# Eight-core decoder trunk: new orders for the first transfers, for the end of attention and for the last tile, and spare products of ones on TensorE

**Trace summary.** How to read it: one execution, slowest core, us unless ns; L and a number is a source line. 1 busy time by engine, 2 the same in 40 slices (tenths; PEclk the granted TensorE clock), 3 DMA queues, 4 the chain that set the end, 5 groups by cost and what they waited for, 6 DMA issues and landing times.

```text
span 3081.2 us, 45337 instructions; the slowest of 8 cores (3062.6 to 3081.2 us)
## 1 busy us (share of the span) xinstructions
PE 2956.8 (96%) x16749; PEld 1439.7 (47%) x16749; DVE 2026.0 (66%) x2222; ACT 1631.6 (53%) x2636; POOL 614.3 (20%) x507
## 2 busy tenths in 40 slices
PE   6999879999999999999999999999999987999997
PEld 3666534444444444444444444444466653444443
DVE  3455568749758888659658695685645556875963
ACT  4455575446534554446546644565456557544652
POOL 0000004304300014304300242242000000430430
PEclk9999999999999999999999999999999999999999
DMA  5211014534544654434453544445221101444463
GB/s 145 42 22 32 15 27 76 86 65 77 85 79 69 101 92 77 85 67 81 79 86 62 88 77 80 72 76 86 42 42 22 32 15 31 77 82 69 80 133 93
DMA packets 50904, 211.42 MB, mean 69 GB/s; under 512 B 5888, under 2 KB 6016, under 8 KB 49664
## 3 DMA queue, kind: packets, MB, share of 16 engines
q0 software_dynamic: 46080, 191.39, 36.6%
q1 hardware_dynamic: 3744, 15.03, 1.5%
q10 hardware_dynamic: 864, 2.10, 0.2%
HBM read 391.47 MB, written 8.39 MB: 130 GB/s over the span
## 4 chain that ended last, share of the span: by engine, by line
PE 87%; DVE 4%; ACT 4%; issue 2%; DMA 2%; DVEq 0%; ACTq 0%; SPq 0%; POOLq 0%
PE PS L641 39%; PE PS L675 20%; PE PS L736 9%; PE PS L745 6%; PE PS L836 3%; PE PS L617 2%; PE PS L784 2%; PE PS L875 2%; PE PS L767 1%; PE PS L706 1%; PE PS L601 1%; DVE TB L1430 1%; DMA X<-xT 1%; DVE TB L1491 1%; ACT SQ L1095 0%
## 5 line engine op out<-in xcount | busy, mean ns | idle before, releaser
L641 PE MATMUL PS<-XN,WB 128*128 128x512 bf16 x5632 | 1221.0, 379 | 8.5 <-DVE TB L1353 5.8
L641 PEld LDWEIGHTS PS<-XN,WB 128*128 128x128 bf16 x5632 | 551.0, 98 | 675.0 <-issue 12.7
L675 PE MATMUL PS<-BIG,WB 128*128 128x512 bf16 x2816 | 613.7, 379 | 0.0
L1353 DVE SCALAR_TENSOR_TENSOR TB<-PS,DWV,TB 128x1023 f32<-128x1023 f32 x352 | 450.6, 1280 | 197.8 <-ACT TB L1013 190.8
L1605 POOL TENSOR_TENSOR BIG<-TB 128x1024 bf16<-128x1024 f32 x176 | 435.9, 2477 | 683.1 <-ACT TB L988 617.2
L1356 DVE SCALAR_TENSOR_TENSOR TB<-PS,DWV,TB 128x1022 f32<-128x1022 f32 x352 | 451.0, 1281 | 37.5 <-DVE TB L1353 0.9
L675 PEld LDWEIGHTS PS<-BIG,WB 128*128 128x128 bf16 x2816 | 275.6, 98 | 332.2
L1013 ACT ACTIVATE TB<-PS,DWV 128x1024 f32<-128x1024 f32 (+1 forms) x352 | 390.1, 1108 | 0.1
L736 PE MATMUL PS<-XN,WB 128*128 128x512 bf16 x1536 | 369.7, 386 | 13.3 <-DVE XN L1269 4.7
L1319 DVE TENSOR_TENSOR TB<-TB 128x512 f32<-128x512 f32 x114 | 78.8, 691 | 269.9 <-ACT TB L973 269.7
L1011 ACT ACTIVATE TB<-PS,HC,DWV 128x1 f32<-128x1 f32 x352 | 104.3, 346 | 234.3 <-PE PS L641 229.3
(11 more groups left out here) (102 smaller groups left out, 2492.0 us busy)
## 6 DMA issues: line engine op xcount, KB each, us to landing
WB<-wup POOLq DMA_DIRECT2D x176, 512.0 KB, 5.2
WB<-wdn POOLq DMA_DIRECT2D x64, 704.0 KB, 6.6
WB<-wqkv POOLq DMA_DIRECT2D x24, 768.0 KB, 8.0
WB<-cwin POOLq DMA_DIRECT2D x16, 768.0 KB, 7.5
WB<-cwout POOLq DMA_DIRECT2D x16, 512.0 KB, 5.7
WB<-pwout POOLq DMA_DIRECT2D x16, 512.0 KB, 5.3
X<-xT SPq DMA_DIRECT2D x4, 1024.0 KB, 28.4
yT<-X SPq DMA_DIRECT2D x4, 1024.0 KB, 13.2
```

The costliest lines, as they stand in the source:

```text
L641: ins = e.matmul(PS[2 * s3 + tt], lhsT=WB[:, lo:lo + 128], rhs=XN[:, xo:xo + 512], start=(kc == 0), stop=(kc == 7))
L675: ins = e.matmul(PS[BK[("dn", l, t, m)]], lhsT=WB[:, lo:lo + 128], rhs=BIG[:, io:io + 512], start=(n == 0), stop=(n == 21))
L1353: e.scalar_tensor_tensor(out=TB[:, o + 1:o + 1024], in0=ps[:, 0:1023], scalar=DWV[:, dwo + 1:dwo + 2], in1=TB[:, o + 1:o + 1024], op0=ALU. ...
```

**Timings so far.**

| what | value |
|---|---|
| time, lowest of 3 runs | 3080.64 us |
| time, the other two runs | 3193.75 and 3210.59 us |
| profiled execution: its time | 3082.74 us |
| profiled execution: span of the slowest core | 3081.2 us |
| spans of the 8 cores | 3062.6 to 3081.2 us |
| mean granted clock of TensorE, by core | 0.992 to 0.996 |
| PE (TensorE) busy | 2956.8 us, 96% |
| DVE (VectorE) busy | 2026.0 us, 66% |
| ACT (ScalarE) busy | 1631.6 us, 53% |
| transfers | 211.42 MB written, 391.47 MB read from HBM |
| busy time of PE in 0 to 20, 20 to 40, 40 to 60 us | 4.4, 15.2, 16.9 us |
| busy time of PE in 340 to 400 us and 400 to 420 us | 49.7 of 60 and 14.0 of 20 us |

**Reference program.**

```python
def rms_norm(x, g):
    xf = x.astype(jnp.float32)
    y = xf * lax.rsqrt(jnp.mean(xf * xf, axis=-1, keepdims=True) + RMS_EPS)
    return (y * g.astype(jnp.float32)).astype(x.dtype)

def conv_ffn(x, w_up, w_dw, w_down):
    h = causal_depthwise_conv(x @ w_up, w_dw)
    g, u = jnp.split(h, 2, axis=-1)
    return (jax.nn.silu(g) * u) @ w_down

def reference(x, norm_g, ...):          # x (8, 2048, 1024) float32, D_FF = 2816
    for i in range(4):
        h = rms_norm(x, norm_g[i, 0])
        # i % 3: 0 dilated_attention_mixer, 1 short_conv_mixer, 2 pooling_mixer
        h = mixer(h, ...)
        x = x + rms_norm(h, norm_g[i, 1])
        h = conv_ffn(rms_norm(x, norm_g[i, 2]), ffn_w_up[i], ffn_w_dw[i], ffn_w_down[i])
        x = x + rms_norm(h, norm_g[i, 3])
    return x
```

**Change tried.** At the start, GpSimd holds weight block 0 back until chunks 4 and 5 of x's first tile have landed, block 1 until half of the second tile has, and block 2 until the other half has; before, block 0 went at once, block 1 waited for the whole first tile and block 2 for the whole second tile. SyncE issues the second tile when chunks 6 and 7 of the first are there, and tiles 3 and 4 only after weight block 1. While the first tile arrives, TensorE computes 20 products of ones with ones whose result nobody reads. In attention, projection units of passes 3, 4 and 10 are placed later among the score steps; the last `den`/`mix` pair, squares and sums at attention's end stand in another order, three more evictions (tile 1, row blocks 5 to 7) go from ScalarE to VectorE, and row blocks 4 and 5 of tile 3 join 6 and 7 inside the first up-projection unit. In the last layer, row blocks 5, 6 and 7 of the last tile are computed in two halves of 256 columns, first the left half of all three, and the norm, residual and store of the tile are done by half; the root of tile 2's norm moves to after the first of these half blocks.

```diff
--- before.py
+++ after.py
@@ -167,10 +167,14 @@
         out += tile(2)
         out += deal(tile(3), [(0, [("mask", 0)])])
     out += [("pj", 0, ("v", b)) for b in range(4)]
-    fill = {0: [(2, u) for u in per_pass(2)[6:]], 1: [(3, u) for u in per_pass(3)], 2: [(4, u) for u in per_pass(4)[:6]], 3: [(4, u) for u in per_pass(4)[6:]],
-            10: [(11, u) for u in per_pass(11)[:6]]}
-    for k in range(4, 10):
+    qk3, v3 = [(3, u) for u in per_pass(3)[:8]], [(3, u) for u in per_pass(3)[8:]]
+    four = [(4, u) for u in per_pass(4)]
+    fill = {0: [(2, u) for u in per_pass(2)[6:]], 1: qk3, 2: v3 + four[:4], 3: four[4:]}
+    for k in range(4, 9):
         fill[k] = [(k + 1, u) for u in per_pass(k + 1)]
+
+    fill[9] = [(10, u) for u in per_pass(10) if u[0] == "q"]
+    fill[10] = [(10, u) for u in per_pass(10) if u[0] == "v"] + [(11, u) for u in per_pass(11)[:6]]
     late = []
 
     def scores(k, j):
@@ -191,6 +195,8 @@
         n = 16 // per_step(ORDER[k][1])
         f = fill[k]
         at = [int((i + 0.5) * 2 * n / len(f)) for i in range(len(f))]
+        if k == 10:
+            at = [0, 1, 2, 3, 5, 7, 9, 11, 13, 15]
         for j in range(n):
             mixes = scores(k, j)
             todo.append((k, j))
@@ -247,13 +253,13 @@
     out += o(0, 3) + q1(0, 1) + pv(4) + o(0, 4) + q1(0, 2) + pj(("v", 3))
     out += o(0, 5) + q1(0, 3) + qk(6) + o(0, 6) + q1(0, 4) + pv(5)
     out += o(0, 7) + q1(0, 5) + qk(7) + [("den", k, 2)] + o(1, 0) + q1(0, 6, 7) + v(1, 0) + [("mix", k, 2)] + pv(6)
-    out += o(1, 1) + q1(1, 0) + p(0, 0) + pv(7) + o(1, 2) + q1(1, 1) + [("den", k, 3)] + p(0, 1) + [("first",)]
-
-    out += o(1, 3) + q1(1, 2) + [("mix", k, 3)] + squares(0, 0, 1)
-    out += o(1, 4) + q1(1, 3) + sums(0, 0, 1) + p(0, 2)
-    out += o(1, 5) + q1(1, 4) + squares(0, 2, 3) + p(0, 3)
-    out += o(1, 6) + q1(1, 5) + sums(0, 2, 3)
-    out += o(1, 7) + q1(1, 6) + squares(0, 4, 5)
+    out += o(1, 1) + q1(1, 0) + pv(7) + p(0, 0) + o(1, 2) + q1(1, 1) + p(0, 1) + [("first",)]
+
+    out += o(1, 3) + q1(1, 2) + p(0, 2)
+    out += o(1, 4) + q1(1, 3) + squares(0, 0, 1) + p(0, 3)
+    out += o(1, 5) + q1(1, 4) + sums(0, 0, 1) + [("den", k, 3), ("mix", k, 3)]
+    out += o(1, 6) + q1(1, 5) + squares(0, 2, 3)
+    out += o(1, 7) + sums(0, 2, 3) + q1(1, 6) + squares(0, 4, 5)
     out += o(2, 0) + q1(1, 7) + v(1, 1) + sums(0, 4, 5) + squares(0, 6, 7) + p(1, 0)
     out += o(2, 1) + sums(0, 6, 7) + v(2, 0) + q1(2, 0) + p(1, 1) + squares(1, 0, 1)
     out += o(2, 2) + q1(2, 1) + p(1, 2) + sums(1, 0, 1) + squares(1, 2, 3)
@@ -262,9 +268,14 @@
     out += o(2, 5) + q1(2, 4) + a(0, 1) + sums(1, 6, 7) + v(2, 1)
     out += o(2, 6) + q1(2, 5) + a(0, 2) + o(2, 7) + q1(2, 6) + a(0, 3)
     out += o(3, 0) + q1(2, 7) + v(1, 2) + a(1, 0)
-    for m in range(1, 6):
-        out += o(3, m) + q1(3, m - 1) + (a(1, m) if m < 4 else [])
+    for m in range(1, 4):
+        out += o(3, m) + q1(3, m - 1) + a(1, m)
     return out
+
+
+def by_vector(l, j, t, m):
+
+    return l % 3 == 0 and j == 1 and (t == 0 or (t, m) in ((1, 5), (1, 6), (1, 7)))
 
 
 def per_step(g):
@@ -390,9 +401,8 @@
                 d[h].pre(nl, nj, 2 - 2 * h, 0, 2, 6, (7, 7, 8, 8))
                 d[h].pre(nl, nj, 3 - 2 * h, 5, 2, 11, (12, 12, 13, 13))
             if h and nxt is None:
-                d[h].post(l, 3, 2, [(0, 14), (1, 14), (2, 15)], root=13)
-                for m in range(7):
-                    d[h].put(2 * m + 2 if m < 5 else m + 9, ("Q", l, 3, 3, m))
+                for m in range(5):
+                    d[h].put(2 * m + 2, ("Q", l, 3, 3, m))
             else:
                 d[h].post(l, 3, 2 * h, four(15, 15, 15, 15) if h and nxt == 2 else [(0, 15)], root=14)
             plan["up", l, h] = u[h].at
@@ -482,6 +492,10 @@
             o = 4096 * t + 512 * c
             return buf[:, o:o + 512 * n]
 
+        def half2(buf, k, x):
+
+            return flat(buf, 2 * k, 3, 2).rearrange("p (c s) -> p c s", c=2)[:, :, 256 * x:256 * x + 256]
+
         def arrival(c, t):
 
             return ("x0c%d" % c if t == 0 else "x1c%d" % (c // 2) if t == 1 else "xld%d" % t, "x")
@@ -582,6 +596,8 @@
                         sn[0] += 1
                         if k == (2, 3, 3):
                             bank = 4
+                        elif k == (3, 3, 2):
+                            bank = mm_bank(("m",) + k)
                         SN[k] = bank
                         take(bank, "act", ("rs",) + k)
                         w.wait_ge(*T.at("dve", ("ssb",) + k))
@@ -590,6 +606,10 @@
             def square_sum(l, j, t, c):
 
                 k = (l, j, t)
+                if k == (3, 3, 3):
+                    last_sum(c, 0)
+                    last_sum(c, 1)
+                    return
                 if c == 0:
                     if l % 3 == 0 and j < 3:
                         SN[k] = 4 + t % 2 if j == 0 else 5 + j
@@ -600,6 +620,26 @@
                 w.wait_ge(*T.at("act", ("sqo" if j % 2 else "sq", l, j, t, c)))
                 e.matmul(PS[SN[k]], lhsT=ONES[:, :], rhs=SB512[QB[(l, j, t, c)]], start=(c == 0), stop=(c == 7)).then_inc(
                     *T.up("pe", ("sqm", l, j, t, c), ("st",) + k))
+                if k == (0, 0, 0) and c % 2:
+
+                    spare(8 if c == 7 else 4)
+
+            def spare(n):
+
+                ones4 = ONES[:, :].unsqueeze(1).broadcast_to([128, 4, 128])
+                for _ in range(n):
+                    e.matmul(PS[2].rearrange("p (b x) -> p b x", b=4), lhsT=ONES[:, :], rhs=ones4, start=True, stop=True)
+
+            def last_sum(c, x):
+
+                k = (3, 3, 3)
+                if c == 0:
+                    take(6 + x, "act", ("rs",) + k + (x,))
+                u = k + (c,) if c < 5 else k + (c, x)
+                w.wait_ge(*T.at("act", ("sqo",) + u))
+                o = 256 * x if c < 5 else 0
+                e.matmul(PS[6 + x][:, 0:256], lhsT=ONES[:, :], rhs=SB512[QB[u]][:, o:o + 256], start=(c == 0), stop=(c == 7)).then_inc(
+                    *T.up("pe", ("sqm",) + u, ("st",) + k + (x,)))
 
             def out_tile(l, wname, nk, mpb, t, in_off, in_cs, it, order, plan):
                 for m in range(8):
@@ -642,20 +682,18 @@
                     if tt:
                         ins.then_inc(*T.up("pe", ("up", l, h, q), ("w", wn)))
                 first = l % 3 == 0 and h == 0
+                if first:
+
+                    for n, (q, tt) in enumerate(((0, 0), (1, 0), (0, 1), (1, 1))):
+                        tile(q, tt)
+                        BK[("pr", l, 3, 4 + n)] = 7
+                        attn_out(l, 3, 4 + n)
+                        square_sum(l, 1, 3, 3 + n)
                 for i in range(22):
                     for wh in range(2):
-                        q = 2 * i + wh
-                        if not first or q > 2:
-                            tile(q, 0)
-                        elif q == 0:
-
-                            for x in range(3):
-                                tile(x, 0)
-                        tile(q, 1)
-                        if first and i == 0:
-                            BK[("pr", l, 3, 6 + wh)] = 7
-                            attn_out(l, 3, 6 + wh)
-                            square_sum(l, 1, 3, 5 + wh)
+                        if not first or i:
+                            tile(2 * i + wh, 0)
+                            tile(2 * i + wh, 1)
                     side(plan[i])
 
             def down(l, h):
@@ -675,8 +713,36 @@
                         ins = e.matmul(PS[BK[("dn", l, t, m)]], lhsT=WB[:, lo:lo + 128], rhs=BIG[:, io:io + 512], start=(n == 0), stop=(n == 21))
                     if n == 21:
                         ins.then_inc(*T.up("pe", ("dn", l, t, m), ("w", wn)))
+
+                def half(m, x, ks):
+
+                    wn, woff = wo[m]
+                    if ks[0] == 0:
+                        take(mm_bank(("dn", 3, 3, m, x)), "act", ("sqo", 3, 3, 3, m, x))
+                    for n in ks:
+                        lo = woff + n * 128
+                        io = n * 1024 + 512 + 256 * x
+                        ins = e.matmul(PS[BK[("dn", 3, 3, m, x)]][:, 0:256], lhsT=WB[:, lo:lo + 128], rhs=BIG[:, io:io + 256], start=(n == 0), stop=(n == 21))
+                    if n == 21:
+                        ins.then_inc(*T.up("pe", ("dn", 3, 3, m, x), ("w", wn)))
                 for n, (m, tt) in enumerate(DOWN):
                     t = 2 * h + tt
+                    if l == 3 and h and n == 13:
+                        half(5, 0, range(22))
+                        side([("M", 3, 3, 2)])
+                        half(6, 0, range(22))
+                        last_sum(5, 0)
+                        half(7, 0, range(22))
+                        last_sum(6, 0)
+                        half(5, 1, range(8))
+                        last_sum(7, 0)
+                        half(5, 1, range(8, 22))
+                        half(6, 1, range(22))
+                        last_sum(5, 1)
```

(108 more changed lines are left out.)

**After the run.** The kernel now needs 0.65% less time.

The changed kernel took 3059.9 us against 3080.6 us (medians of five executions each), 0.9935 of the time before (95% interval 0.9918 to 0.9952): about 21 us less. The forecast was 3064 us, 3048 to 3079.

A forecast was written before the change was run, and what follows sets the result against it. The prediction took TensorE, busy 96% of the span, to bound the kernel. Start 8.5, attention 6 and tail 3 us summed to about 18 us off 3082, giving 3064 us, range 3048 to 3079.

The forecast's parts named there:

- attention 6 us: Ends of the two attentions: shorter TensorE waits were to gain 3 us in each of two layers, 6 us in all.
- a third back: Attention's end, 340 to 440 us: a third of TensorE's 6.7 and 5.0 us waits regained, 3 us a layer.
- the 6.7 us: TensorE's wait from 340 to 440 us, taken as for denominators; later projections were to fill it.
- the 5.0 us: TensorE's wait from 340 to 440 us, taken as for evictions and expected to shorten.
- the second wait: TensorE's 5.0 us at attention's end; VectorE's three evictions and the later last mix were to shorten it.
- the start 8.5 us: First 60 us: earlier weight block 2 was to gain 8 to 9 us, entered in the sum as 8.5.
- the earlier landing of weight block 2: Start: block 2, reaching TensorE at 42.50 us before, was to land at 32 to 35 us; gain 8 to 9 us.
- Nothing behind it waits for a transfer: Start: after weight block 2 lands, no later work was to wait for transfers; gain 8 to 9 us.
- block 0 would land after the norm: Start: weight block 0, now held back, was to arrive after the norm, with the clock low again; 0 to 2 us.
- the spare products at the start would be lost: Start: faster products were possible after the spare ones, but the clock was expected low again; 0 to 2 us.
- the tail: Kernel's end: VectorE was to end some 10 us after the last product, 13.2 us before; gain 3 us.

**Why the total held and its terms did not.**

The cause of the gain is attention in layers 0 and 3, and there above all the order of the work at its end. With all of the attention part undone the kernel took 3076 us against 3060 us; with only the order at attention's end undone, and with it the two output blocks that the change moved behind the first product of the FFN, it took 3069 us. ScalarE works in the order of issue, and before the change the last softmax denominators stood ahead of squares of the output projection's results, which TensorE needs for the norm: ScalarE waited 1.62 us for VectorE, worked on the denominators for 1.9 us, and TensorE waited 3.4 us for a square behind them. With the denominators three output blocks later and the next norm's squares one block later that wait is gone, and the stage from the first product of the output projection to the first of the FFN fell from 63.8 to 57.0 us in both layers. Those 6.8 us are three things of about equal size, by the profiles of layer 0: TensorE is idle for 13.0 us in place of 15.4 us, 2.1 us of products were moved behind the stage, and the others, now at the full clock, take some 2 us less.

- The forecast gave attention 6 us; its stages in both layers show 17.9 us (2.4 and 6.8 in layer 0, 1.7 and 6.9 in layer 3), of which 1.2 us a layer come back behind them as moved work. This is the term that was mis-sized. It said "a third back" of 11.7 us of waits in each layer (a third is 3.9 us; it took 3), without looking at what ScalarE did in the longest of them. It also misread both rows: the 6.7 us are not for the denominators but for VectorE's accumulation behind the score steps, and the 5.0 us are not for evictions but for the squares of the output blocks. Undone singly, the order with the two moved blocks gives back 6.0 and 5.8 us, the later placing of projections among the score steps 2.3 and 1.9, the three evictions 1.4 and 1.4; together undone 9.3 and 9.2. The forecast had the later denominators and the evictions together as the cure of the second wait and did not ask which of the two; the evictions are the small one.
- It left out that a wait also costs behind its end, through TensorE's clock. In the kernel before, the granted clock was half for 3.4 to 6.8 us near 403 us and for 3.4 us near 362 us, on all eight cores; after the change on none. For the stretch near 362 us this is the whole gain of the later placing: the idle time of that stage stayed (16.5 and 16.8 us), and in all nine profiles it takes about 278.8 us without a stretch at the low clock, 280.5 us with 3.4 us of it and 282.1 us with 6.8 us. Near 403 us it is a smaller part: with spare products in the wait, and nothing else changed, the clock stayed up, the products took 2 us less, and the stage fell by 1.0 us. The Trainium skill, page "TensorE: Matmul & The Clock Gate", section "What's actually happening", calls the low clock the default that activity releases; the trace agrees, with four products at 1.91 us behind the wait and 1.02 us where TensorE was kept busy.
- The forecast gave the start 8.5 us; it brought 2.0 us. Two steps failed. The forecast took the earlier landing of weight block 2 as the gain, but in the kernel before TensorE stood idle ahead of that block's work for only 3.87 us on the slowest core and 1.6 to 3.1 us on the others, so 8.5 us were never there. The block landed at 33.9 to 38.6 us, where 32 to 35 us were forecast. And "Nothing behind it waits for a transfer" was wrong: block 2 came earlier only by making blocks 0 and 1 late. Each is now issued behind a part of x, at 11.27 and 25.18 us on the slowest core, and TensorE waits 7.26 and 1.41 us for them there, where it had waited for neither. The rate of the transfers in the first 20 us fell with it, from 215 to 179 GB/s (means of the cores). With block 0 issued at once the rate was no better, 169 GB/s, the first tile of x landed later in its place, and the kernel took the same 3059.9 us. The forecast did say that block 0 would land after the norm; it did not charge the wait to the sum.
- It was right that the spare products at the start would be lost, for the reason it gave: they raise the clock (1.91 us for 4, then 1.89 us for 8), TensorE then stands until block 0 lands, and the granted clock from 18 to 28 us is 0.51. Without them the kernel took 3060.6 and 3062.1 us, no difference that can be measured.
- It was right on the tail. It expected VectorE to end some 10 us after the last down product in place of 13.2, and it ends 10.2 us after it; from that product to the end 12.8 us pass in place of 16.3. The halved products give 0.5 us of this back: 22 halves take 2.56 us where 22 whole ones took 4.91 us, 0.2 us more for each of three row blocks. That leaves the 3 us of the forecast.
- Not foreseen: the FFN of layer 3, from its first product to TensorE's last, took 2.8 us longer. 0.8 us of it lie in the first up-projection, which took in the two output blocks, and 2.4 us in the second, where each core waits once for a weight block, some 15 us behind the issue of the first two tiles' store: 0.2 to 2.6 us before where the wait is put down to the block, 1.8 to 4.8 us after. With the attention part undone it was 0.6 to 2.3 us. Why the wait varies was not settled. That the cores run closer together and store at the same time does not explain it: their spans lie 12 us apart with the change and 12 us apart with its attention part undone.

So the total was met by luck, because errors cancelled. By the profiles there were 12 us too little for attention and 6.5 us too much for the start, and 3.4 us came back in the stages between and behind the attentions, for which no term stood. The forecast also counted from 3082 us, the time of the profiled execution, where the kernel before took 3080.6 us.

**What to carry to other kernels.**

When TensorE waits for an engine that works in order, read what that engine did just ahead of the awaited operation: a short one that itself waited costs both waits. Moving it back removes its own wait, but its work still holds up what stands behind it (1.20 us here), so count all waits of the stage and not only the one that went. Look at the granted clock behind each group of waits: here a stage whose idle time stayed the same got 1.7 us shorter for each 3.4 us in which the clock was no longer half. Before a transfer is made to land sooner, read how long the engine really waited for it, on every core. Also charge each wait that the new order makes at the stage that uses the later ones. Spare products gained 1.0 us a layer where real products followed at once, and nothing where a wait of up to 7 us followed.

**What was not expected of the hardware.**

- Ahead of the first change of the clock in a trace, the granted clock tells nothing: in the kernel before it stands at 1.00 from 21 to 30 us, where ten products take 4.42 us. That is 0.44 us each, where the 16 products from 33.23 us on take 3.61 us, 0.23 us each.

```profile
21.00:30.00 9.00, 7.24 (x16) 1.87 (x17) 4.64 (x8) 1.62 (x3) 1.04 (x2) 1.00 1.03 259
```

- In the changed kernel the clock that the spare products had raised fell again while TensorE stood idle: they end at 15.09 us, the granted clock falls at 17.6 us on the slowest core, the first real product starts at 22.34 us, and the clock is full again only at 27.8 us. So most of the first 16 projection products ran at half the clock (slowest core, 18 to 28 us):

```profile
18.00:28.00 10.00, 5.66 (x14) 2.05 (x15) 2.47 (x4) 2.89 (x5) 0.53 (x1) 0.51 0.97 232
```
